# Hybrid encoder step on 8 cores: ring places counted in slot order, low weights made four units ahead, the output projection's third unit split

## Chip, cores and metric

The kernel runs on the eight cores of one Trainium2 chip. Every core executes the same program on its own share of the tokens; the cores don't exchange data. The metric is device time in microseconds (us) of the slowest core, median over the runs.

## What is computed

One layer of a streaming encoder, for a prompt of 1024 frames and 64 new frames of a second stream, all in float32. Cut to what matters here:

```python
h = rms_norm(x, ln_mix_g)
u, vg, q, k, v, gates = split(h @ w_in)
a_out = gmlp_spatial(gelu(u), layer_norm(gelu(vg)), w_s, b_s)
b_out = sliding-window attention(q, k, v, sinks)          # window 128, ALiBi
gate_a, gate_b = split(sigmoid(gates))
merged = gate_a * (a_out @ w_pa) + gate_b * (b_out @ w_pb)
x = x + merged @ w_o
a, val = split(rms_norm(x, ln_ffn_g) @ w_up)
x = x + (gelu(causal_dwconv3(a)) * val) @ w_down
y = rms_norm(x, ln_final_g)
```

D is 1024, the feed-forward width is 2816. Every core needs all weights (about 77 MB of traffic) for its 142 tokens.

## The kernel before

Weights stand in DRAM as a list of slots of 128 x 1024 float32 (512 KB). SP's queue loads them in slot order into a ring of 12 raw buffers `w` (L416). The work is a list of units, one per 128 output features: k, v and vg (early, at higher precision), then u, q, gb, ga, pa, pb and o (8 units each), then pairs a, val (22 of each), then d (8). Each engine walks this list in order in a program written out by hand, and semaphores join them.

A unit is computed in one of two ways, chosen by the table `whole` (L114):

- whole: 8 float32 products of a raw slot (L1195; each is two records in the trace), 142 columns each. The result lies in one PSUM region. The raw buffer is given back when the unit is done.
- split: ScalarE (ACT) copies the slot rounded into `w_hi` (L558, `weight_high`), VectorE (DVE) makes the remainder `w_lo` in bf16 (L780, `weight_low`). TensorE (PE) multiplies `w_hi` with the high and low halves `hl` of the operand side by side (L1175, 284 columns), then `w_lo` with a bf16 copy `b` (L1180). The raw buffer is given back once `w_lo` is made. The two regions of the result are added: ACT copies one to `tmp` (L567) and DVE adds (L794); for o and d DVE adds both itself (L809, L811).

Halves of an operand are made by `high_halves` on ACT (L589 and L590) and `low_halves` on DVE (L772). `w_hi` and `w_lo` are rings of 6. A split slot's place in them, and the count of `w_hi_done` and `w_lo_done` that stands for it, is its index in the list `SPLIT`: `PLACE[n]` (L127). ACT makes the high weight of the slot 5 units ahead at the beginning of a unit (`AHEAD_HI`), DVE the low weight of the slot 3 units ahead (`AHEAD_LO`), before the unit's own work.

The stage around the output projection: in pb, DVE finishes unit m in `combine`, then adds the gated branch to write `merged[m-1]` (L1050) and makes the low half of m-3. The units o read `merged` k by k. Units o0, o1 and o2 are whole, o3 to o7 split. The last three low halves of `merged` (k = 5, 6, 7) are made at the end of o0, o1 and o2, and the last two high halves (k = 6, 7) in ACT's o0 and o1.

The last stage: `SLOTS_OF` gives d0 and d1 their slots in the order in which TensorE uses them, `DOWN_STEPS`:

```python
DOWN_STEPS = [(0, 0), (0, 1), (1, 0), (1, 1), (0, 2), (1, 2)] + [(m, c) ...]
```

Called s+0 to s+5 below: d0 holds s, s+1 and s+4, d1 holds s+2, s+3 and s+5. `SPLIT` is built unit by unit, so before the change its order is s, s+1, s+4, s+2, s+3, s+5, though the weights are made in slot order. The low weight of s+3 (`BEFORE_GATES`) is made by hand in the last val unit, ahead of the last gates; s+4 and what follows come behind the gates, in d0.

Of the kernel before, what the change touches and what calls it, by code (L numbers as in the profile page):

```python
# [32 lines left out]
KT = D // P  # L33
# [48 lines left out]
SLOTS_OF, SLOT_COLS, FREED = [], [], []  # L82
# [30 lines left out]

def whole(kind, m):  # L114

    return {"u": m < 6, "gb": m % 3 == 0, "pa": m == 0, "pb": m in (0, 1, 7), "o": m < 3,
            "a": m < 4 or m > 20, "val": m % 2 == 0 or m < 4 or m > 20}.get(kind, False)


# [2 lines left out]

FACTOR_LATE = 2
WHOLE = [whole(*unit) for unit in UNITS]

SPLIT = [n for unit, mine in enumerate(SLOTS_OF) for n in mine if not WHOLE[unit] and (unit == 0 or mine != SLOTS_OF[unit - 1])]
PLACE = {n: i for i, n in enumerate(SPLIT)}  # L127

BY_TMP = [not WHOLE[n] and UNITS[n][0] not in ("o", "d") for n in range(len(UNITS))]
# [5 lines left out]
RING_EXACT = 5  # L135
SQ = 4
AHEAD_HI = 5
AHEAD_LO = 3


COLS = {}
# [57 lines left out]
def program(nc, xt, xact, wall, cols, rows, ws1, ws2, tabs, cache_kt, cache_v, y_out, k_out, v_out, vn_out, conv_out):  # L199
    with ExitStack() as ctx:  # L200
# [352 lines left out]
        def _(act):  # L553
# [121 lines left out]
            for n in range(EARLY, len(UNITS)):  # L675
                kind, m = UNITS[n]
                if kind == "a" and m:
                    begin_convolution(m - 1)
                if (kind, m) == ("val", FT - 1):
                    begin_convolution(m)  # L680
                for c in slots_ahead(n, AHEAD_HI):
                    weight_high(c)
                if (kind, m) == ("u", 0):
                    gelu_values(2)
                    gelu_values(3)
                if kind == "o" and m:
                    squares(m - 1, x1[:, m - 1, :], x1_ready, sq2_ready, acc2_step)
                if kind == "d" and m:
                    squares(m - 1, x2[:, m - 1, 0:NG], x2_ready, sq3_ready, acc3_step)
                if BY_TMP[n]:  # L690
                    low_region(n)
                elif WHOLE[n] and ( kind in BY_ACT or kind == "val" and m >= FACTOR_LATE):
                    whole_out(n)
                if (kind, m) == ("q", 1):
                    for h in range(2):
                        for i in range(4 * h, 4 * h + 4):
                            act.wait_ge(*out_of(UNIT["u", i]))
                        uh = u[:, 4 * h:4 * h + 4, :]
                        act.activation(uh, uh, ACT.Gelu_apprx_tanh).then_inc(u_gelu, 1)
                if step_at(n, EXP_LAG) is not None:  # L700
                    exponents(step_at(n, EXP_LAG))
                if step_at(n, TURN_LAG) is not None:
                    turned_out(step_at(n, TURN_LAG))
                if kind == "ga" and m in (0, 2):
                    high_halves("a", 2 * m, 2 * m + 4)
                if kind == "pa" and m >= 4:

                    sigmoid(m - 4)
                if kind == "pa" and m in (6, 7):
                    high_halves("o", 4 * (m - 6), 4 * (m - 6) + 4)  # L710

                if kind == "pb" and m >= 2:
                    high_halves("merged", m - 2, m - 1)
                if kind == "o" and m < 2:
                    high_halves("merged", KT - 2 + m, KT - 1 + m)
                if (kind, m) == ("a", 0):
                    squares(KT - 1, x1[:, KT - 1, :], x1_ready, sq2_ready, acc2_step)
                if (kind, m) == ("val", FACTOR_LATE - 1):
                    high_halves("x1n", 0, KT)
                if kind == "a":  # L720
                    if m >= 2:
                        gelu_gate(m - 2)
                    if m >= 4:
                        gated_high(m - 4)
                if (kind, m) == ("d", 4):

                    act.wait_ge(eps_ready, 1)
                    act.activation(root[:, 2:3], eps[:], ACT.Sqrt)
                if (kind, m) == ("val", FT - 1):
                    gelu_gate(FT - 2)  # L730
                    gelu_gate(FT - 1)
                    for f in range(FT - 4, FT):
                        gated_high(f)
# [8 lines left out]
        def _(dve):  # L742
# [266 lines left out]

            for n in range(EARLY, len(UNITS)):  # L1010
                kind, m = UNITS[n]
                for c in slots_ahead(n, AHEAD_LO):
                    if c != BEFORE_GATES:
                        weight_low(c)
                if not (WHOLE[n] and kind in BY_ACT):
                    if kind in ("u", "gb", "ga", "pa"):
                        total(n, LATER[kind][:, m, :])
                    if kind == "q":
                        queries(m)
                if kind == "u":  # L1020
                    layer_norm(*divmod(m, 4))
                if kind == "q":
                    if m == 4:
                        for h in range(2):
                            for t in range(2):
                                gating(h, t)
                    if m == 5:
                        negative_sinks()
                if step_at(n, SHARE_LAG) is not None:
                    shares(step_at(n, SHARE_LAG))  # L1030
                if step_at(n, MAX_LAG) is not None:
                    maxima(step_at(n, MAX_LAG))
                if step_at(n, ATTEND_LAG) is not None:
                    attended(step_at(n, ATTEND_LAG))
                if kind == "ga" and m in (1, 3):
                    low_halves("a", 2 * m - 2, 2 * m + 2)
                if kind == "pa" and m in (6, 7):
                    low_halves("o", 4 * (m - 6), 4 * (m - 6) + 4)
                if kind == "pb":

                    if m % 4 == 0:
                        dve.wait_ge(sig_ready, 3 + m // 4)
                    if m >= 2:

                        dve.wait_ge(source["merged"], m - 1)
                    combine(n, mb[:, m % 2, :], merged[:, m, :], 0, gate_b[:, m, :], ALU.mult, mb_ready)
                    for k in ([m - 1] if m else []) + ([m] if m == KT - 1 else []):
                        dve.wait_ge(mb_ready, k + 1)
                        dve.wait_ge(gated_a, k // 4 + 1)
                        dve.tensor_tensor(merged[:, k, :], mb[:, k % 2, :], pa[:, k, :], ALU.add).then_inc(source["merged"], 1)  # L1050
                    if m >= 3:
                        low_halves("merged", m - 3, m - 2)
                if kind == "o":

                    if m:
                        add_squares(m - 1, sq2_ready, acc2_step, NA)
                    combine(n, x1[:, m, :], mb[:, m % 2, :], 0, xa[:, m, :], ALU.add, x1_ready)
                    if m < 3:
                        low_halves("merged", KT - 3 + m, KT - 2 + m)
                    dve.wait_ge(x1_ready, m + 1)  # L1060
                    dve.tensor_scalar(xn[:, m, :], x1[:, m, :], column("ffn_g", m), None, ALU.mult).then_inc(source["x1g"], 1)
                if (kind, m) == ("a", 0):
                    add_squares(KT - 1, sq2_ready, acc2_step, NA)
                    mean_squares(1, mcol2)
                    factor_rows(1, rstd2[:], rstd2_ready, 1)
                    dve.tensor_tensor(a_op[:], xn[:], rstd2[:].unsqueeze(1).broadcast_to([P, KT, NA]), ALU.mult).then_inc(source["x1n"], KT)
                if (kind, m) == ("a", FACTOR_LATE):
                    low_halves("x1n", 0, KT)
                if kind == "a":
                    gate_row(m)  # L1070
                if kind == "val":
                    value_row(m)
                if (kind, m) == ("val", FT - 1):
                    convolve(FT - 1, 1)
                    convolve(FT - 1, 2)
                    weight_low(BEFORE_GATES)
                    for f in range(FT - 3, FT):
                        gated(f)
                        gated_low(f - 2)
                    gated_low(FT - 2)  # L1080
                    gated_low(FT - 1)
                if kind == "d":

                    if m:
                        add_squares(m - 1, sq3_ready, acc3_step, NG)
                    combine(n, x2[:, m, 0:NG], av[:, m % 2, 0:NG], 0, x1[:, m, HALO:NA], ALU.add, x2_ready)
# [411 lines left out]
```

## Time and profile before

| | us |
|---|---|
| median of 3 runs | 302.68 (302.26 to 303.94) |
| profiled execution, its own time | 300.69 |
| its span on the page, and the cores' spans | 297.9; 294.6 to 298.1 |
| TensorE busy | 285.1 (96%) |
| VectorE busy | 233.2 (78%) |
| ScalarE busy | 193.4 (65%) |
| mean granted TensorE clock, core 0 | 0.992 |

The span runs from the first to the last instruction of one core; 2.8 us of the execution's own time lie around it. Busy shares are means over stages with different limits. The timeline lists records in order of time with the idle time ahead of them and its releaser; PEld is the weight load that runs beside the products, and shows a wait for a weight first.

### The profile page before, as it was taken

The page shows a single profiled execution, that of the slowest core. Times are in us where ns is not written, and L with a number is a line of the kernel's source. Part 1 is how long each engine was busy: PE and PEld are TensorE (multiplying, and loading weights), DVE is VectorE, ACT ScalarE, POOL GpSimd, SP SyncE. Part 2 cuts the span into 40 slices and gives each one's busy share as a digit, 9 for nine tenths or more (in the row PEclk, how much of TensorE's full clock was granted, in tenths as well). Part 3 has the DMA queues.
Part 4 walks back from the last instruction along what each step waited for, and adds up shares of the span by engine and source line. Part 5 has one row for each costly group of instructions (what it writes and reads, how often), then busy time and mean ns, then how long its engine had stood idle before and what let it go on. Part 6 is the DMA issues. An engine that isn't in the chain of part 4 may idle for free. (4 is left out here: it accounts for less than half of the span.)

```text
span 297.9 us, 6657 instructions; the slowest of 8 cores (294.6 to 298.1 us)
## 1 busy us (share of the span) xinstructions
PE 285.1 (96%) x2451; PEld 261.0 (88%) x2451; DVE 233.2 (78%) x546; ACT 193.4 (65%) x395; POOL 44.4 (15%) x76
## 2 busy tenths in 40 slices
PE   7899999999999999999999899999999999999980
PEld 2699888999988888898989899999999999899970
DVE  3575677889878799974798937888999979999921
ACT  3686065558378697668848106988888877787510
POOL 0000260013094240001100000100010001031310
PEclk9999999999999999999999999999999999999995
DMA  6999999999998799179498979999999999996005
GB/s 177 313 343 330 245 343 303 317 314 341 333 308 277 227 288 268 45 220 300 146 289 252 301 238 259 262 297 307 311 308 323 305 277 283 315 317 222 0 0 77
DMA packets 23631, 77.29 MB, mean 259 GB/s; under 512 B 3568, under 2 KB 5008, under 8 KB 23472
## 3 DMA queue, kind: packets, MB, share of 16 engines
q1 hardware_dynamic: 22768, 75.89, 82.8%
q10 hardware_dynamic: 544, 0.29, 0.7%
q0 software_dynamic: 288, 0.70, 0.6%
q8 instruction: 19, 0.31, 0.4%
q14 instruction: 12, 0.10, 0.1%
HBM read 75.59 MB, written 1.27 MB: 258 GB/s over the span
## 5 line engine op out<-in xcount | busy, mean ns | idle before, releaser
L558 ACT ACTIVATE w_hi<-w 128x1024 fp32r<-128x1024 f32 (+1 forms) x101 | 103.5, 1033 | 28.9 <-DMA w<-wall 24.7
L780 DVE TENSOR_TENSOR w_lo<-w,w_hi 128x1024 bf16<-128x1024 f32 (+1 forms) x89 | 106.7, 1213 | 1.2 <-ACT w_hi L558 0.3
L1175 PE MATMUL ps<-hl,w_hi 128*128 128x284 f32 x520 | 84.6, 304 | 1.2 <-DVE hl L772 0.9
L1175 PEld LDWEIGHTS ps<-hl,w_hi 128*128 128x128 f32 x520 | 70.7, 189 | 5.2 <-issue 3.2
L1180 PE MATMUL ps<-b,w_lo 128*128 128x142 bf16 x520 | 44.3, 226 | 0.0
L1180 PEld LDWEIGHTS ps<-b,w_lo 128*128 128x128 bf16 x520 | 32.2, 98 | 4.3
L1195 PE MATMUL ps<-a_op,w 128*128 128x142 f32 x256 | 33.5, 286 | 0.1
L1195 PEld LDWEIGHTS ps<-a_op,w 128*128 128x128 f32 x256 | 31.7, 190 | 0.4 <-issue 0.4
L567 ACT ACTIVATE tmp<-ps 128x142 f32<-128x142 f32 x60 | 17.0, 283 | 20.1 <-PE ps L1180 20.0
L1224 PE MATMUL ps<-ghl,w_hi 128*128 128x280 f32 x176 | 28.5, 303 | 0.6 <-DVE w_lo L780 0.6
L1224 PEld LDWEIGHTS ps<-ghl,w_hi 128*128 128x128 f32 x176 | 23.7, 189 | 0.7 <-DVE w_lo L780 0.7
L1195 PE MATMUL ps<-xn,w 128*128 128x142 f32 x176 | 22.6, 285 | 0.0
L1195 PEld LDWEIGHTS ps<-xn,w 128*128 128x128 f32 x176 | 21.8, 189 | 0.4 <-issue 0.3
L780 DVE TENSOR_TENSOR w_lo_exact<-w,w_hi 128x1024 fp32r<-128x1024 f32 x12 | 15.2, 1286 | 8.4 <-ACT w_hi L558 8.2
L1159 PE MATMUL ps<-w_hi,xg_hi 128*128 128x512 f32 (+1 forms) x56 | 19.4, 347 | 0.0
L1159 PE MATMUL ps<-w_lo_exact,xg_hi 128*128 128x512 f32 (+1 forms) x56 | 19.3, 344 | 0.0
L1159 PE MATMUL ps<-w_hi,xg_lo 128*128 128x512 f32 (+1 forms) x56 | 19.2, 343 | 0.0
L965 DVE SCALAR_TENSOR_TENSOR cv<-a_row,col,cv 128x140 f32<-128x140 f32 x44 | 15.7, 357 | 1.0 <-ACT cv L650 0.8
L650 ACT ACTIVATE cv<-a_row,col 128x140 f32<-128x140 f32 x22 | 10.9, 497 | 8.4 <-DVE a_row L988 8.4
L507 POOL COPY tails<-a_row 128x4 f32<-128x4 f32 x22 | 5.6, 255 | 66.9 <-DVE a_row L988 66.9
L1227 PE MATMUL ps<-gb,w_lo 128*128 128x140 bf16 x176 | 15.0, 225 | 0.0
L1227 PEld LDWEIGHTS ps<-gb,w_lo 128*128 128x128 bf16 x176 | 10.7, 97 | 1.6
(157 smaller groups left out, 402.2 us busy)
## 6 DMA issues: line engine op xcount, KB each, us to landing
w<-wall SPq DMA_DIRECT2D x128, 512.0 KB, 8.6
w<-wall SPq DMA_DIRECT2D x8, 384.0 KB, 8.2
row<-rows SPq DMA_DIRECT2D x1, 1600.0 KB, 23.6
x<-xt SPq DMA_DIRECT2D x4, 384.0 KB, 8.6
xa<-xa SPq DMA_DIRECT2D x1, 568.0 KB, 14.8
w<-ws SPq DMA_DIRECT2D x1, 512.0 KB, 23.0
tab<-tabs SPq DMA_DIRECT2D x1, 384.0 KB, 12.9
y<-u_merged_x SPq DMA_DIRECT2D x2, 140.0 KB, 4.8
```

The lines of the kernel that those rows point to most:

```text
L507: pool.tensor_copy(tails[:, f], ends).then_inc(tail_kept, 1)
L558: act.activation(high_part(n), raw(n), ACT.Copy).then_inc(w_hi_done, 1)
L567: act.activation(tmp[:, i % 3, :], bank(n)[:, NA:2 * NA], ACT.Copy).then_inc(tmp_ready, 1)
L650: act.activation(cv[:, f % DEEP], a_row[:, f % 2, 0:NG], ACT.Identity, bias=column("conv_b", f), scale=column("conv_w", f))\
L780: dve.tensor_tensor(low_part(n), raw(n), high_part(n).bitcast(F32), ALU.subtract).then_inc(w_lo_done, 1)
L965: dve.scalar_tensor_tensor(c, a[:, i:NG + i], column("conv_w", i * FT + f), c, ALU.mult, ALU.add).then_inc(conv_step, 1)
L1159: last = pe.matmul(bank(first + t)[:, 0:width], b[:, k, at:at + P], a(slot)[:, width * (k % per):][:, 0:width], start=k == 0 and i == 0, s ...
L1175: pe.matmul(bank(n)[:, 0:2 * NA], high_part(slot)[:, P * k:P * k + P], hl[:, k].rearrange("p h t -> p (h t)"), start=k == 0, stop=k == KT ...
L1180: last = pe.matmul(bank(n)[:, 0:NA], low_part(slot)[:, P * k:P * k + P], b[:, k, :], start=False, stop=k == KT - 1, skip_group_check=True)
L1195: last = pe.matmul(bank(n)[:, 0:NA], raw(slot)[:, P * k:P * k + P], src[:, k, :], start=k == 0, stop=k == KT - 1)
L1224: pe.matmul(bank(n)[:, 0:2 * NG], high_part(slot)[:, P * (k - k0):P * (k - k0) + P], ghl[:, k].rearrange("p h t -> p (h t)"), start=k == 0 ...
L1227: last = pe.matmul(bank(n)[:, 0:NG], low_part(slot)[:, P * (k - k0):P * (k - k0) + P], gb16[:, k, :], start=False, stop=k == FT - 1, skip_ ...
```

## The change

Four edits:

1. `SPLIT` is sorted, so places and counts go in slot order.
2. `AHEAD_LO` goes from 3 to 4: DVE makes each low weight one unit earlier in its program.
3. o2 is split instead of whole, so ACT makes one more high weight and DVE one more low weight.
4. ACT makes the high halves 6 and 7 of `merged` both in o0. DVE makes the low halves 5 and 6 at the beginning of o0, ahead of the low weight, and 7 at its end.

```diff
-    return {... "pb": m in (0, 1, 7), "o": m < 3,
+    return {... "pb": m in (0, 1, 7), "o": m < 2,
-SPLIT = [n for unit, mine in enumerate(SLOTS_OF) for n in mine if not WHOLE[unit] and (unit == 0 or mine != SLOTS_OF[unit - 1])]
+SPLIT = sorted({n for unit, mine in enumerate(SLOTS_OF) for n in mine if not WHOLE[unit]})
-AHEAD_LO = 3
+AHEAD_LO = 4
 ACT, at the end of its unit:
-                if kind == "o" and m < 2:
-                    high_halves("merged", KT - 2 + m, KT - 1 + m)
+                if (kind, m) == ("o", 0):
+                    high_halves("merged", KT - 2, KT - 1)
+                    high_halves("merged", KT - 1, KT)
 DVE, at the beginning of its unit:
                 kind, m = UNITS[n]
+                if (kind, m) == ("o", 0):
+                    low_halves("merged", KT - 3, KT - 2)
+                    low_halves("merged", KT - 2, KT - 1)
                 for c in slots_ahead(n, AHEAD_LO):
                     if c != BEFORE_GATES:
                         weight_low(c)
 DVE, in a unit o behind combine:
-                    if m < 3:
-                        low_halves("merged", KT - 3 + m, KT - 2 + m)
+                    if m == 0:
+                        low_halves("merged", KT - 1, KT)
```

## Rows read from the trace of the kernel before

**Rows 1.** Page, part 1: busy us, share of the span, instructions

```profile
PE 285.1 (96%) x2451; PEld 261.0 (88%) x2451; DVE 233.2 (78%) x546; ACT 193.4 (65%) x395; POOL 44.4 (15%) x76
```

**Rows 2.** Waits of PEld, whole span: who for whom, us, times, longest

```profile
PEld ps L1175 <- DVE hl L772: 1.1, 1, 1.1
...
PEld ps L1224 <- DVE w_lo L780: 0.7, 1, 0.7
...
PEld ps L1175 <- DVE w_lo L780: 0.7, 2, 0.5
...
PEld ps L1195 <- DVE u_merged_x L1050: 0.3, 1, 0.3
```

**Rows 3.** Chain that ended last: start, us, what; a split and a whole product

```profile
166.39 1.10 PE ps L1175 x8
167.49 0.52 PE ps L1180 x8
...
191.22 1.99 PE ps L1195 x16
```

**Rows 4.** Timeline of PE, 149 to 166: start, us, instruction, idle before

```profile
149.67 1.29 PE L1175 MATMUL ps<-hl,w_hi 128*128 128x284 f32 x8
...
159.00 4.42 PEld L1195 LDWEIGHTS ps<-u_merged_x,w 128*128 128x128 f32 x36 [0.30 <-DVE u_merged_x L1050]
...
163.38 1.17 PE L1175 MATMUL ps<-hl,w_hi 128*128 128x284 f32 x7
...
165.47 0.40 PE L1175 MATMUL ps<-hl,w_hi 128*128 128x284 f32 x1 [0.92 <-DVE hl L772]
```

**Rows 5.** Timeline of DVE, pb2 to o3

```profile
151.36 0.30 DVE L794 TENSOR_TENSOR u_merged_x<-ps,tmp 128x142 f32<-128x142 f32 x1
...
152.35 1.22 DVE L780 TENSOR_TENSOR w_lo<-w,w_hi 128x1024 bf16<-128x1024 f32 x1
...
157.12 0.31 DVE L794 TENSOR_TENSOR u_merged_x<-ps,tmp 128x142 f32<-128x142 f32 x1 [0.58 <-ACT tmp L567]
...
158.12 0.30 DVE L802 TENSOR_TENSOR mb<-ps,gate_b 128x142 f32<-128x142 f32 x1
...
159.29 1.22 DVE L780 TENSOR_TENSOR w_lo<-w,w_hi 128x1024 bf16<-128x1024 f32 x1
...
160.43 0.30 DVE L802 TENSOR_TENSOR o_x<-ps,xa 128x142 f32<-128x142 f32 x1
...
160.88 0.31 DVE L772 TENSOR_TENSOR hl<-u_merged_x,hl 128x142 fp32r<-128x142 f32 x1
...
165.11 0.31 DVE L772 TENSOR_TENSOR hl<-u_merged_x,hl 128x142 fp32r<-128x142 f32 x1
```

**Rows 6.** Timeline of ACT: a high weight in pb6 and the copy behind it

```profile
155.81 1.04 ACT L558 ACTIVATE w_hi<-w 128x1024 fp32r<-128x1024 f32 x1
156.76 0.27 ACT L567 ACTIVATE tmp<-ps 128x142 f32<-128x142 f32 x1
```

**Rows 7.** Timeline, 252 to 257: PE and DVE at the first steps of d

```profile
252.72 1.27 PE L1224 MATMUL ps<-ghl,w_hi 128*128 128x280 f32 x8
252.75 1.22 DVE L780 TENSOR_TENSOR w_lo<-w,w_hi 128x1024 bf16<-128x1024 f32 x1
...
254.31 1.28 PE L1224 MATMUL ps<-ghl,w_hi 128*128 128x280 f32 x8
...
255.65 4.09 DVE L780 TENSOR_TENSOR w_lo<-w,w_hi 128x768 bf16<-128x768 f32 x4
...
256.66 1.30 PE L1224 MATMUL ps<-ghl,w_hi 128*128 128x280 f32 x8 [0.56 <-DVE w_lo L780]
```

**Rows 8.** Windows: us, busy of PE, PEld, DVE, ACT, POOL (records), granted clock, DMA share, GB/s

```profile
190.00:250.00 60.00, 60.00 (x564) 58.34 (x563) 54.66 (x137) 51.37 (x134) 4.41 (x17) 1.00 0.99 306
...
290.00:292.00 2.00, 0.09 (x1) 0.00 (x0) 1.52 (x4) 0.00 (x0) 0.00 (x0) 1.00 0.21 60
292.00:298.00 6.00, 0.00 (x0) 0.00 (x0) 0.00 (x0) 0.00 (x0) 0.00 (x0) 0.62 0.61 76
```

More of the change, by code:

```diff
@@ L114, in whole @@
 def whole(kind, m):
-    return {"u": m < 6, "gb": m % 3 == 0, "pa": m == 0, "pb": m in (0, 1, 7), "o": m < 3,
+    return {"u": m < 6, "gb": m % 3 == 0, "pa": m == 0, "pb": m in (0, 1, 7), "o": m < 2,
             "a": m < 4 or m > 20, "val": m % 2 == 0 or m < 4 or m > 20}.get(kind, False)
```

## The prediction, made before the changed kernel was timed

> **What bounds the kernel now.** I read the busy shares first, then the waits of the weight loads on all cores, then the timeline around each of those waits. TensorE is busy 285.1 us of a span of 297.9 [rows 1], so only its pauses and its work can change the time. The waits say where the pauses are [rows 2]: behind the first few products only four places in the whole span make TensorE wait for something this change touches. 1.1 us for a low half of `merged` (L772), 0.7 us for a low weight in d (L1224), 0.7 us in two pieces for low weights (L1175, units pb5 and pb6), and 0.3 us for `merged` itself in o0 (L1195). All of it is 2.8 us, under 1% of the time, and the other seven cores show the same four places (core 7 with two more waits of the third kind). The rest of the path is product behind product; in the a and val stage TensorE is busy 60.00 of 60 us [rows 8].
>
> The prices of a product come from the chain of waits [rows 3]: a split one 1.10 + 0.52 = 1.62 us, a whole one 1.99 us.
>
> **Step 1: the ring order, in d.** The third step of d starts at 254.31 and the fourth at 256.66, while the second and third are 254.31 - 252.72 = 1.59 apart [rows 7]. So the fourth is late by 256.66 - 254.31 - 1.59 = 0.76 us. It reads slot s+3, whose low weight is the one that DVE starts at 252.75 and has done near 253.9. But it waits for a count that only s+4 brings, since `SPLIT` puts s+4 ahead of s+2; s+4 is the first of the four low weights at 255.65. Sorted, the count is that of s+3, done 2 us before the step can start at 255.90. What is late next is the fifth step (0, 2), at 257.5: it needs s+4 (first of four in 4.09 us from 255.65, so about 256.6) and the last gates, which DVE has finished when it begins these low weights. Neither is late. Term: -0.76 us. Bounds: 0 if the fourth or fifth step meets another wait, -0.76 at most. The high ring is also reused in a new order here; no later step of d waits for a weight [rows 2], and sorting only brings its releases earlier, so I take it at nothing.
>
> **Step 2: low weights one unit earlier, outside pb and o.** DVE does the same work and only the unit in front of which a low weight stands changes. From 190 to 250 DVE is busy 54.66 of 60 us and TensorE never waits [rows 8]. A low weight could now stall DVE if ACT had not yet made its high weight. ACT makes that five units ahead, one unit before, and ahead of the copy `tmp` for which DVE waits in any case, so it is there. At the first split units of the a stage (a3) I expect DVE to wait 1 to 2 us once, where the next product that needs its result is over 4 us away. Taken at 0. If the cover went, one low weight, 1.14 us (159.29 to 160.43) [rows 5], would be the price.
>
> **Step 3: pb and o.** This is where the change adds something, so I replay DVE. `AHEAD_LO` of 4 moves the low weights of pb2 to pb6 to the units pa6 to pb2. DVE's instructions up to the total of pb2 at 151.36 keep their times; only which weight is made differs. Two results:
>
> - The waits in front of pb5 and pb6 vanish, and TensorE arrives at o0 after 149.67 + 3 x 1.62 + 1.99 = 156.5 [rows 3, 4].
> - In pb3 no low weight is left. Its total starts at 152.35, where the low weight of pb6 stood, not 1.14 later [rows 5].
>
> From there a unit takes DVE 0.99 (151.36 to 152.35, its next instruction of the kind). pb4 begins at 153.34. In pb5 ACT now first makes the high weight of o2, 0.95 ahead of the copy (155.81 to 156.76), and DVE takes the copy up 0.36 later (157.12) [rows 5, 6]. ACT can begin with it when it has taken the halves of `merged[2]`, near 153.7, so the total of pb5 starts near 155.0 and not 154.3. Then pb6 has a low weight (o2) in front: 155.0 + 0.99 + 1.14 = 157.1; pb7 has another (o3): 157.1 + 0.99 + 1.14 = 159.25. Before, pb7's product was taken up at 158.12 [rows 5]: 1.13 late. What is queued behind it on DVE is `merged[6]` and `merged[7]`, and o0 waits for those: its weight loads went on at 159.00 [rows 4] and go on at 160.13. So the 0.7 us gained in front of pb5 and pb6 only lengthen the pause in o0, to about 2 us. That is the new wait.
>
> Bounds of this lateness: if ACT's extra high weight doesn't hold up pb5, 158.6, which is 0.5 late; if the gain in pb3 is lost to some other wait of DVE, 2.28 late. I take 1.13, worked from the nearest rows.
>
> Behind o0 the gains follow. The low halves 5 and 6 stand ahead of o0's low weight, 7 behind its combine. The combine comes near 162.0, the half 0.45 later (160.43 to 160.88) [rows 5] and is ready at 162.8. o2, now split and first to read the halves, needs it at its eighth product, 0.97 after its start near 162.6: at 163.6. It fits with 0.8 us to spare; ACT's last high half, now in o0, is done near 161. So:
>
> - late at o0: +1.13
> - o2 split, not whole: 1.62 - 1.99 = -0.37
> - o3's wait is gone. Its eighth product began at 165.47 and would have at 163.38 + 7 x 0.14 = 164.36 [rows 4]; the half it waited for was made from 165.11 [rows 5]: -1.11
>
> Sum of step 3: -0.35 us, with ends -1.0 (0.5 late) and +0.8 (2.28 late). The low weights of o5 to o7 then come with a lead of 3 us or more, and the a stage begins 0.35 earlier with its inputs in time. One more high and low weight are hidden, as ACT has idle time in o and DVE catches up in o4 to o7.
>
> **Sum.** -0.76 - 0.35 = -1.1 us. The profiled execution took 300.69 us and would take 299.6. Its own time lies 2 us below the median of the runs, 302.68; the difference in us carries over: 301.6.
>
> **Rivals.**
>
> - DVE's gain in pb3 is lost, since its chain or ACT's is fuller than my replay: pb7 2.28 late, step 3 at +0.8, together 0.0: 302.7. For it: DVE still waited 0.58 us for ACT at pb6 [rows 5], so ACT is near the path, and gets 1.04 us more there.
> - ACT's extra copy is hidden: step 3 at -1.0, together -1.8: 300.9.
> - The change in d does not take: another wait takes the place of the 0.76 (the gates, say). Only -0.35: 302.3. Against it: 2 us of spare in the counts above.
> - Slower: TensorE's clock. The pause in o0 grows to about 2 us, the longest in the middle of the kernel. If the granted clock fell there from 2.4 to 1.2 GHz and stayed down for o1, o2 and o3 (1.99 + 1.62 + 1.62 = 5.2 us), those would take twice as long: +5.2 - 1.1 = +4.1, or 306.8. It decides once over 1.1 us of products (at full speed) run at the lower clock. Against it: from 290 to 292 TensorE is busy 0.09 us and the granted clock is still 1.00; it falls only in the next window, 0.62 over 292 to 298 [rows 8].
>
> The Trainium skill (TensorE: Matmul & The Clock Gate, HAM oscillation) says that idle gaps between bursts of products can bring the array to half rate, and that the products which follow pay for it. By that rule the pause I predict in o0 is the danger of this change; the end of this trace agrees that the clock falls in idle time, but not after so short a pause.
>
> **How the numbers follow.** Forecast (-0.6 to -1.4) 0.55, extra copy hidden 0.20, pb3 gain lost 0.13, d without effect 0.08, clock 0.04. About 0.5% (1.5 us) is what a measurement of this kernel can tell from no change. Faster by more: most of the second case and the lower edge of the first, 0.26. Slower by more: the clock and a stray run, 0.06. Within: 0.68. The range takes in the ends -1.8 and 0.0, and some 0.4 us that medians of three runs differ by (302.26 to 303.94 here): 300.4 to 303.0.
>
> **What would show it.** Right: no wait of L1224 for a low weight, steps of d 1.59 apart; no wait in front of pb5 and pb6; a pause near 2 us in o0 for `merged`, with pb7's take-up 1.1 us later against pb2's; no wait of o2 or o3 for `hl`. Wrong: a wait of o2 for the last low half; a pause in o0 under 1.5 or over 3 us; a granted clock under 1.00 between 150 and 170; a new wait in the a stage.

## Result and profile after

The changed kernel took 301.16 us, median of 6 runs, beside 302.96 for the kernel before (302.26 to 303.94, also 6). Two of the six, 317.91 and 318.09 us, were in a slow state, in which cores 4 and 5 ran at a mean granted clock of 0.904 or 0.905 and took 315 to 316 us, so the ratio is that of the four others (300.66 to 301.27, median 300.92): 0.9932, 95% interval 0.9909 to 0.9956, or 2.1 us less (1.3 to 2.8). The forecast was 1.1 us less.

The two profiled executions alone would have misled: 300.78 us after, 300.69 before. Part of the reason is in the timeline, below. The page's first part hardly moved against [rows 1]; one more low and one more high weight are in it.

```profile
PE 286.6 (96%) x2451; PEld 262.6 (88%) x2451; DVE 234.1 (78%) x548; ACT 194.8 (65%) x396; POOL 44.5 (15%) x76
```

The waits of the weight loads on core 0 of the kernel after: who for whom, us, times, longest. They answer to [rows 2].

```profile
PEld ps L1199 <- DVE u_merged_x L1054: 2.1, 2, 1.8
...
PEld ps L1179 <- DVE w_lo L781: 0.8, 2, 0.5
```

Of the four waits of before, those for a low half (1.1) and for d's low weight (0.7) are gone. The one for `merged` in o0 has grown from 0.3 to 2.1. The two waits for low weights that stand there now lie at 71 and 82 us, far ahead of pb. The first is of a kind that cores 2, 5 and 7 show in the kernel before too; the second, 0.33 us, is new and on every core.

The timeline of PE on core 0 after: pb2 to o3, and the second to fourth step of d (start, us, instruction, idle time before). It answers to [rows 4, 7].

```profile
149.51 1.29 PE L1179 MATMUL ps<-hl,w_hi 128*128 128x284 f32 x8
...
151.12 1.29 PE L1179 MATMUL ps<-hl,w_hi 128*128 128x284 f32 x8
...
152.74 1.29 PE L1179 MATMUL ps<-hl,w_hi 128*128 128x284 f32 x8
...
156.38 1.97 PE L1199 MATMUL ps<-u_merged_x,w 128*128 128x142 f32 x12
159.93 4.36 PE L1199 MATMUL ps<-u_merged_x,w 128*128 128x142 f32 x20 [1.58 <-DVE u_merged_x L1054]
164.01 1.30 PE L1179 MATMUL ps<-hl,w_hi 128*128 128x284 f32 x8
...
253.79 1.27 PE L1228 MATMUL ps<-ghl,w_hi 128*128 128x280 f32 x8
...
255.37 1.28 PE L1228 MATMUL ps<-ghl,w_hi 128*128 128x280 f32 x8
...
256.96 1.27 PE L1228 MATMUL ps<-ghl,w_hi 128*128 128x280 f32 x8
```

The products of pb follow each other at 1.61 to 1.62 us with no wait, and those of d at 1.58 and 1.59. In o0 TensorE stands still for 1.58 us, and then 20 records of o0 and o1 take 4.36 us. The same 20 records on core 3:

```profile
159.60 2.69 PE L1199 MATMUL ps<-u_merged_x,w 128*128 128x142 f32 x20 [1.58 <-DVE u_merged_x L1054]
162.03 1.31 PE L1179 MATMUL ps<-hl,w_hi 128*128 128x284 f32 x8
```

4.36 - 2.69 = 1.67 us. The windows of core 0 say why (us, busy of PE, PEld, DVE, ACT, POOL, granted clock, DMA share, GB/s):

```profile
156.00:160.00 4.00, 2.33 (x18) 1.91 (x16) 3.75 (x9) 3.17 (x9) 0.00 (x0) 1.00 0.80 246
160.00:162.00 2.00, 2.00 (x11) 2.00 (x12) 2.00 (x6) 1.81 (x5) 0.00 (x0) 0.66 0.36 82
162.00:164.00 2.00, 2.00 (x11) 2.00 (x10) 1.74 (x4) 1.27 (x2) 0.00 (x0) 0.50 0.60 231
164.00:168.00 4.00, 4.00 (x39) 3.86 (x39) 3.35 (x8) 0.65 (x2) 0.00 (x0) 0.99 0.60 131
```

The granted clock fell to the 1.2 GHz level right behind the pause and was back at 2.4 GHz by about 164: 2 x 0.34 + 2 x 0.50 = 1.68 us of full speed lost. Cores 0 and 4 show it; the other six keep 1.00 through the same pause. Core 0 is the slowest core of this execution: 298.7 us, by my estimate 297.0 without the fall (298.7 - 1.67). Then core 7 would be the slowest, with 298.0, beside 298.1 before. So the fall hides 0.7 us of the gain in this pair; the rest is hidden by when each core begins pb and how long its tail is (see Experiments).

VectorE in the same stretch, answering to [rows 5], and the first low weight of the a stage:

```profile
151.25 0.30 DVE L795 TENSOR_TENSOR u_merged_x<-ps,tmp 128x142 f32<-128x142 f32 x1
...
154.79 0.31 DVE L795 TENSOR_TENSOR u_merged_x<-ps,tmp 128x142 f32<-128x142 f32 x1 [0.59 <-ACT tmp L567]
...
155.79 1.22 DVE L781 TENSOR_TENSOR w_lo<-w,w_hi 128x1024 bf16<-128x1024 f32 x1
...
157.92 1.22 DVE L781 TENSOR_TENSOR w_lo<-w,w_hi 128x1024 bf16<-128x1024 f32 x1
159.06 0.30 DVE L803 TENSOR_TENSOR mb<-ps,gate_b 128x142 f32<-128x142 f32 x1
...
189.45 1.23 DVE L781 TENSOR_TENSOR w_lo<-w,w_hi 128x1024 bf16<-128x1024 f32 x1 [1.68 <-ACT w_hi L558]
```

pb5's total waits 0.59 for ACT, the low weights of o2 and o3 stand ahead of the totals of pb6 and pb7, and pb7 is taken up 159.06 - 151.25 = 7.81 us after pb2's total. Before it was 158.12 - 151.36 = 6.76 [rows 5].

### The profile page after: what moved, and what is told of

It reads as the page before. It is cut to its first block, busy times and chain, and to the rows that moved or that the text cites. A ratio compares the mean times of both kernels' runs of the same rounds, so it can differ in the third digit from the quotient of the medians.

```text
span 298.7 us, 6661 instructions; the slowest of 8 cores (294.5 to 298.7 us)
## 1 busy us (share of the span) xinstructions
PE 286.6 (96%) x2451; PEld 262.6 (88%) x2451; DVE 234.1 (78%) x548; ACT 194.8 (65%) x396; POOL 44.5 (15%) x76
## 4 chain that ended last, share of the span: by engine, by line
PE 65%; SPq 12%; DVE 7%; DMA 6%; issue 3%; ACT 3%; POOL 0%; DVEq 0%; ACTq 0%
PE ps L1179 20%; PE ps L1199 16%; PE ps L1184 9%; PE ps L1228 8%; SPq L416 7%; DMA w<-wall 6%; PE ps L1231 4%; DVE w_lo L781 3%; SPq L435 2%; PE ps L1286 2%; PE ps L1327 2%; PE ps L1309 1%; PE ps L1212 1%; PE ps L1269 1%; SPq L433 1%
## 5 line engine op out<-in xcount | busy, mean ns | idle before, releaser
L558 ACT ACTIVATE w_hi<-w 128x1024 fp32r<-128x1024 f32 (+1 forms) x102 | 104.8, 1034 | 30.0 <-DMA w<-wall 26.1
L1179 PE MATMUL ps<-hl,w_hi 128*128 128x284 f32 x528 | 85.5, 304 | 0.3 <-DVE u_merged_x L795 0.3
L1179 PEld LDWEIGHTS ps<-hl,w_hi 128*128 128x128 f32 x528 | 71.8, 189 | 3.7 <-issue 2.8
L1184 PE MATMUL ps<-b,w_lo 128*128 128x142 bf16 x528 | 44.9, 226 | 0.0
L781 DVE TENSOR_TENSOR w_lo_exact<-w,w_hi 128x1024 fp32r<-128x1024 f32 x12 | 14.6, 1241 | 9.3 <-ACT w_hi L558 9.2
```

The lines of the kernel that those rows point to most:

```text
L558: act.activation(high_part(n), raw(n), ACT.Copy).then_inc(w_hi_done, 1)
L781: dve.tensor_tensor(low_part(n), raw(n), high_part(n).bitcast(F32), ALU.subtract).then_inc(w_lo_done, 1)
L1179: pe.matmul(bank(n)[:, 0:2 * NA], high_part(slot)[:, P * k:P * k + P], hl[:, k].rearrange("p h t -> p (h t)"), start=k == 0, stop=k == KT ...
L1184: last = pe.matmul(bank(n)[:, 0:NA], low_part(slot)[:, P * k:P * k + P], b[:, k, :], start=False, stop=k == KT - 1, skip_group_check=True)
```

## Experiments

The runs of one kernel scatter by more than the terms in question, as each core begins pb at its own time (141.4 to 143.4 us before) and the tail behind d takes 8.6 to 11.9 us over all kernels. So beside the times I compare three stretches of each core: from the first product of pb to the first of a pair of a; from there to the first of d; and from there to the end of d's last product with a high weight. Within one kernel these agree on the eight cores to 0.04 us, cores whose clock fell set aside (their first stretch is 1.64 to 1.68 longer, on one core 1.5). The last column counts those.

| kernel | time, us | ratio (95%) | pb to a | a to d | d | sum | against before | clock fell |
|---|---|---|---|---|---|---|---|---|
| before | | | 30.24 | 78.42 | 35.65 | 144.31 | | 0 of 8 |
| change | 300.92 | 0.9932 (0.9909 to 0.9956) | 29.78 | 78.42 | 34.87 | 143.07 | -1.24 | 2 |
| e1, change again | 299.74 | 0.9954 (0.9929 to 0.9978) | 29.77 | 78.42 | 34.87 | 143.06 | -1.25 | 1 |
| e2, ring order alone | 300.35 | 0.9968 (0.9949 to 0.9986) | 30.24 | 78.42 | 34.87 | 143.53 | -0.78 | 0 |
| e3, change, o2 whole | 298.82 | 0.9910 (0.9882 to 0.9937) | 28.95 | 78.42 | 34.87 | 142.24 | -2.07 | 0 |
| e4, change, pause filled | 299.30 | 0.9926 (0.9897 to 0.9956) | 29.77 | 78.42 | 34.87 | 143.06 | -1.25 | 0 |
| e5, e3 and o3's low weight later | 297.23 | 0.9895 (0.9878 to 0.9913) | 27.91 | 78.82 | 34.87 | 141.60 | -2.71 | 0 |
| e6, halves alone | 299.28 | one run | 29.04 | 78.88 | 35.64 | 143.56 | -0.75 | 0 |
| e7, lead of four alone | 300.27 | one run | 30.15 | 78.42 | 35.27 | 143.84 | -0.47 | 0 |
| e8, change, longer pause | 302.68 | one run | 30.91 | 78.42 | 34.87 | 144.20 | -0.11 | 5 |
| e9, change, old ring order | 300.72 | one run | 29.78 | 78.42 | 35.27 | 143.47 | -0.84 | 4 |
| e10, change, lead of three | 299.84 | one run | 30.42 | 79.02 | 34.87 | 144.31 | 0.00 | 0 |

e1 to e4 ran on one chip beside the kernel before at 301.46, e5 to e10 on another at 300.37; the times of single runs say little beside these. The ratios are not quotients of the medians shown, and differ from them by up to 0.001.

**e1: the change again**, on the chip of e2 to e4.

> The changed kernel again, on the same chip as the next three. Theory P (pause): the change moves TensorE's end by -0.76 us in d and -0.35 us in o on every core, and on the cores whose granted clock falls behind the pause in o0 it gives 1.67 us back (cores 0 and 4 in the profiled run after the change). So each run should have cores in two groups, and the slowest core is now and then one of the second group: ratio to before 0.994 to 1.000. Rival S (start): the cores differ by when their first weights land, the clock plays no part in the slowest core's time: ratio 0.9963, all cores alike behind pb.

Measured: 0.9954, 1.4 us less (0.7 to 2.1), the same stretches, one core with a fall.

**e2: the ring order alone.**

```diff
 # kernel before, with only
+SPLIT = sorted({n for unit, mine in enumerate(SLOTS_OF) for n in mine if not WHOLE[unit]})
```

> The kernel before with sorted places and counts alone. Theory P: the fourth step of d starts 1.59 us after the third instead of 2.35, nothing else moves: -0.76 us, ratio 0.9975. Rival (the count was not what the step waited for): the step still waits for a low weight or for the gates, ratio 1.000.

The third and fourth step of d, timeline of PE:

```profile
254.61 1.28 PE L1224 MATMUL ps<-ghl,w_hi 128*128 128x280 f32 x8
...
256.20 1.27 PE L1224 MATMUL ps<-ghl,w_hi 128*128 128x280 f32 x8
```

They are 1.59 apart with no wait, and only d is shorter, by 0.78. The step was late for the count, not for its weight.

**e7 and e9: the lead of four alone, and the change with the old order of the ring.**

```diff
 # e7, kernel before with only
+AHEAD_LO = 4
 # e9, the change with
+SPLIT = [n for unit, mine in enumerate(SLOTS_OF) for n in mine if not WHOLE[unit] and (unit == 0 or mine != SLOTS_OF[unit - 1])]
```

> The kernel before with only the low weights made four units ahead. The waits in front of pb5 and pb6 (0.7 us) go, but one low weight now stands in front of pb7's product, where pb3 lost one, so merged comes when it came: the 0.7 us turn into a pause of 0.8 to 1.0 us in o0, o3 waits as before, first product of pb to first of a 30.2 us. If the waits in front of pb5 and pb6 were on the path, 29.5 us.

> The changed kernel with the places and counts of the kernel before, so only the ring order undone. The run with the low weights four ahead alone showed 0.37 us of wait in d's fourth step, half of before's 0.76, as the low weights in d came earlier too. If that is what the other edits leave, the fourth step of d starts 1.95 us after the third and the end is 0.4 us later than the changed kernel; if the ring order alone carries the term, 2.35 us and 0.76 us. The pause in o0 is that of the change, 2.1 us: a fall of the clock on 0 to 4 of 8 cores, 1.7 us each.

The third and fourth step of d in e7:

```profile
254.07 1.28 PE L1224 MATMUL ps<-ghl,w_hi 128*128 128x280 f32 x8
...
256.03 1.29 PE L1224 MATMUL ps<-ghl,w_hi 128*128 128x280 f32 x8 [0.17 <-DVE w_lo L780]
```

1.96 apart in e7 and in e9, so 0.37 late and not 0.76. With a lead of four the wrong count comes 0.39 us sooner. The two edits remove the same wait: the lead takes 35.65 - 35.27 = 0.38 of it, the order the other 0.40, or all of it where it is alone. At o0, e7 shows the trade without the other edits: the two waits of pb vanish, so that o0 starts 14.03 instead of 14.82 us after pb's first product, and o0 then pauses 0.79.

**e6: the halves alone.**

```diff
 # kernel before, with only edit 4
+                if (kind, m) == ("o", 0):
+                    low_halves("merged", KT - 3, KT - 2)
+                    low_halves("merged", KT - 2, KT - 1)
```

> The kernel before with only the last high and low halves of merged moved into o0 (o2 whole, old ring order, low weights three units ahead). If o3 waited for the place of the last low half in VectorE's program, its wait of 1.1 us goes and nothing else changes: first product of pb to first of a 30.24 - 1.11 = 29.1 us, less than the whole change's 29.78. If the half is late for another reason (its sum, ScalarE's copy), 30.2.

The timeline of PE of core 0, o0 to o2, o3, and the first pair of a:

```profile
156.85 6.35 PE L1199 MATMUL ps<-u_merged_x,w 128*128 128x142 f32 x48
162.94 1.29 PE L1179 MATMUL ps<-hl,w_hi 128*128 128x284 f32 x8
...
172.94 2.69 PE L1212 MATMUL ps<-xn,w 128*128 128x142 f32 x20 [0.20 <-DVE xn L1065]
```

o3 has all its halves: its eight records stand together. 30.24 - 29.04 = 1.20 us is gained in o, and 0.46 given back at the first pair of a, where the operand `xn` of the last unit o is now what comes last. The change doesn't show that wait.

**e10: the change with a lead of three.**

```diff
 # the change, with
+AHEAD_LO = 3
```

> The changed kernel with the low weights three units ahead as before. The waits of 0.7 us in front of pb5 and pb6 are back, and the pause in o0 is shorter by as much (1.3 to 1.4 us), as VectorE's chain to merged holds the same five low weights behind pb0: first product of pb to first of a 29.8 us as in the change, d as in the change. If the lead of four units gains on the path, 30.5 us. With the shorter pause no fall of the clock, if the length of the pause decides.

I expected a shorter pause and the same stretch as in the change. It is 0.64 longer, o0 pauses for the same 1.58, and 0.60 more is lost at the first pair of a, again by a wait for `xn`. VectorE's timeline says why:

```profile
150.87 0.30 DVE L795 TENSOR_TENSOR u_merged_x<-ps,tmp 128x142 f32<-128x142 f32 x1
...
155.64 0.30 DVE L795 TENSOR_TENSOR u_merged_x<-ps,tmp 128x142 f32<-128x142 f32 x1 [0.58 <-ACT tmp L567]
...
157.18 0.31 DVE L795 TENSOR_TENSOR u_merged_x<-ps,tmp 128x142 f32<-128x142 f32 x1 [0.46 <-ACT tmp L567]
...
159.31 0.30 DVE L803 TENSOR_TENSOR mb<-ps,gate_b 128x142 f32<-128x142 f32 x1
```

Two totals wait for ACT's copy, which stands behind high weights in ACT's program, and pb7 is taken up 159.31 - 150.87 = 8.44 us after pb2's total, 0.63 later than in the change. So the lead of four is worth 144.31 - 143.07 = 1.24 us inside the change, as much as all of its gain. My reading of the rows: an early low weight fills time that VectorE otherwise spends waiting for ACT (here 0.58 + 0.46, in the change 0.59). That is 0.45 of the 0.63; no run isolates it.

**e3: the change with o2 whole, as before.**

```diff
 # the change, with
+    return {... "o": m < 3,
```

> The changed kernel with the third unit of the output projection whole again: one low weight less ahead of pb7's product on VectorE, one high weight less on ScalarE. Theory P: VectorE takes up pb7 about 1.1 us earlier against pb2, the pause in o0 halves to about 1 us, o2 costs 0.37 us more: -0.75 us against the changed kernel on a core without a fall of the clock, and no fall at all, so up to -2.4 us on a core that had one. Rival (the split of o2 is what gains): +0.4 us against the changed kernel.

The timeline of PE of core 0 in o0:

```profile
157.22 1.62 PE L1199 MATMUL ps<-u_merged_x,w 128*128 128x142 f32 x12
159.64 4.63 PE L1199 MATMUL ps<-u_merged_x,w 128*128 128x142 f32 x36 [0.80 <-DVE u_merged_x L1054]
```

The pause is 0.80, not 1.58, no clock fell, and pb to a is 0.83 shorter than in the change. VectorE in the same stretch:

```profile
152.09 0.30 DVE L795 TENSOR_TENSOR u_merged_x<-ps,tmp 128x142 f32<-128x142 f32 x1
...
158.76 0.30 DVE L803 TENSOR_TENSOR mb<-ps,gate_b 128x142 f32<-128x142 f32 x1
```

pb7 is taken up 158.76 - 152.09 = 6.67 us after pb2's total, 7.81 - 6.67 = 1.14 sooner than in the change: the price of one low weight. So splitting o2 doesn't pay: its product is 0.37 shorter, but its low weight stands ahead of pb6's total.

**e4 and e8: does the pause bring the clock down?** In e4, 7 products of zeros that compute nothing fill the pause. In e8 a second subtraction into a buffer that nobody reads stands ahead of pb7's total.

```diff
 # e4: PE, o0, ahead of the operand's wait
+                    if n == UNIT["o", 0] and k in FILL:          # FILL = {5: 1, 6: 6}
+                        idle_products(FILL[k], mix_bank)
 # e8: DVE, pb7
+                            dve.tensor_tensor(bias[...], raw(c), high_part(c).bitcast(F32), ALU.subtract)
                         weight_low(c)
```

> The changed kernel with seven idle products of zeros, 512 columns each, put into o0 ahead of its sixth and seventh k, where TensorE pauses: some 1.5 us of activity in a pause of 2.1 us, and no other change. Theory P: no core shows a granted clock under 1.00 between 156 and 168 us; cores end as those of the changed kernel without a fall, the slowest core 0 to 1.7 us earlier. Rival S: the same falls and the same time as the changed kernel, or later by the idle products where they don't fit the pause (up to 0.3 us).

> The changed kernel with one more subtraction of the size of a low weight in front of pb7's product on VectorE, its result written to a dead tile. If VectorE's chain is what o0 waits for, o0 goes on 1.14 us later and the pause grows from 2.1 to about 3.2 us: first product of pb to first of a 29.78 + 1.14 = 30.9 us where the clock stays, and if the pause is what makes the clock fall, more cores show a fall (3 of 16 profiled cores did with the pause of 2.1 us, none of 24 with shorter ones), each 1.7 us more. Rival (the falls have nothing to do with the pause): no more falls than in the change, 0 to 3 of 8.

The timeline of PE in e4, core 0:

```profile
155.98 1.97 PE L1202 MATMUL ps<-u_merged_x,w 128*128 128x142 f32 x12
157.79 1.46 PE L1113 MATMUL ps<-zeros 128*128 128x512 bf16 x6
159.53 2.69 PE L1202 MATMUL ps<-u_merged_x,w 128*128 128x142 f32 x20 [0.29 <-DVE u_merged_x L1055]
```

and in e8, core 4:

```profile
156.44 1.96 PE L1202 MATMUL ps<-u_merged_x,w 128*128 128x142 f32 x12
161.12 4.36 PE L1202 MATMUL ps<-u_merged_x,w 128*128 128x142 f32 x20 [2.71 <-DVE u_merged_x L1057]
```

e4 has the same stretches, as its products end before the operand comes, and no core falls. In e8 the pause is 2.71 us, the stretch 1.13 longer, and 5 of 8 cores fall: the 20 records take 4.36 on three of them, 4.13 and 4.21 on the other two. Over all kernels, by the wait of the weight loads in o0:

| wait in o0, us | kernels | cores whose clock fell |
|---|---|---|
| up to 1.1 | before, e2 to e7 (e4 filled) | 0 of 56 |
| 1.8 to 1.9, on six cores in one piece | e10 | 0 of 8 |
| 2.1 in two pieces | change, e1, e9 | 7 of 24 |
| 3.2 in two pieces | e8 | 5 of 8 |

Falls came only behind the longer waits, and filling the pause leaves none (0 of 8 where 2 or 3 would have been likely); the counts of e4 and of e10 alone are too small to prove anything.

**e5: o2 whole, and o3's low weight behind the last `merged`.** e3 still has one low weight, that of o3, ahead of pb7's total. Here it is made at the beginning of o0, behind the low halves 5 and 6.

```diff
 # the change with "o": m < 3, HELD = SLOTS_OF[UNIT["o", 3]][0], and on DVE
                 if (kind, m) == ("o", 0):
                     low_halves("merged", KT - 3, KT - 2)
                     low_halves("merged", KT - 2, KT - 1)
+                    weight_low(HELD)
                 for c in slots_ahead(n, AHEAD_LO):
-                    if c != BEFORE_GATES:
+                    if c not in (BEFORE_GATES, HELD):
```

> As the run with o2 whole, and the low weight of o3 made at the beginning of o0 behind the last sums of merged instead of ahead of pb7's product. If VectorE's chain up to merged is what o0 waits for, the pause of 0.8 us that is left in o0 goes: first product of pb to first of a 28.95 - 0.8 = 28.1 to 28.2 us (before 30.24, the change 29.78), d as in the change (-0.78): -2.9 us against before, ratio 0.990. If ScalarE's copies are what is late next, 28.5 to 28.9 and the pause stays at 0.3 us or more.

The timeline of PE of core 2, o0 to o2 and the first pair of a:

```profile
156.81 5.99 PE L1201 MATMUL ps<-u_merged_x,w 128*128 128x142 f32 x48
...
170.68 4.50 PE L1214 MATMUL ps<-xn,w 128*128 128x142 f32 x32
```

All 48 records of o0, o1 and o2 stand together at 3 x 1.99 us, without a pause. pb to a is 1.04 shorter than in e3, and 0.40 comes back behind it, where the weight load of the first pair waits for `xn`; I had not expected that, so the sum is -2.71 and not -2.9. The time is 297.23 us, 0.9895 (0.9878 to 0.9913) of the kernel before. By the sum of the stretches that is 1.47 better than the change and 0.64 better than e3; the intervals of the ratios of e3 and e5 overlap.

## Why the prediction was right, and where it was not

- **The order of work.** Pauses of TensorE were the place to look. a to d stayed at 78.42 on every core, and the change acts where it was said to act. The 1.24 us per core lie near the 1.1 forecast, and 1.1 lies within the intervals of one of the two measurements (0.7 to 2.1) and just outside the other (1.3 to 2.8). How much of 2.1 is more than 1.24 can't be settled: starts of pb and tails scatter by 2 to 3 us. That the total came out near the forecast is in part luck: the falls of the clock, which it leaves out, are in some of the runs.
- **Step 1, d: -0.76, measured -0.78.** Right in size and, alone (e2), in cause. Inside the change, half of it would have come from the lead of four without the order (e7, e9), which the prediction didn't see: it replayed that edit in pb and not in d.
- **Step 2: taken at 0, held from a to d.** VectorE waits 1.68 us for a high weight at a3, as foreseen, and TensorE doesn't. Ahead of pb, the new wait of a weight load at 82 us (0.33) costs nothing either: from the first split product of u to the first of pb the quickest cores take 78.96 us before and 78.97 after.
- **Step 3: -0.35, measured 29.78 - 30.24 = -0.46.** The waits ahead of pb5 and pb6 went, ACT's extra high weight held pb5 back, pb7 came 7.81 - 6.76 = 1.05 late (predicted 1.13), and o2 and o3 don't wait for a half. The term that was mis-sized is this lateness, by 0.08; it makes up most of the 0.11 between the sums. What I did not draw from my own sum is that the edits of step 3 work against each other: without o2's split the same stretch gives -1.29 (e3).
- **The rivals on the gain.** pb3's gain was not lost, ACT's extra copy was not hidden (0.59 us at pb5), d took effect.
- **The clock: this step failed.** I gave it 0.04 and a price of 5.2 us on all of o1 to o3. A granted clock under 1.00 between 150 and 170 was one of my own signs of being wrong, and it showed. The fall came on 3 of the 16 profiled cores of the change, at 1.65 to 1.68 us each and not 5.2, since the clock was back before o2 began (164 on core 0). My argument, that [rows 8] show 1.00 over 290 to 292 with TensorE all but idle, spoke of one core's end and could not exclude it. The Trainium skill (TensorE: Matmul & The Clock Gate, HAM oscillation) says that idle gaps between bursts of products, when long enough, bring the array to half rate and that the next products pay; the 20 records at 4.36 instead of 2.69 agree, behind 1.58 us without a product. As only the slowest core counts, a fall on one core in eight can be enough to take the gain from a run.

## What to carry to other kernels

A wait removed in front of a consumer is a gain only if the operand behind it comes earlier too: replay the producing engine's program up to the last operand, and put ahead of that operand nothing that can wait (e5 is the change with that done). Weigh a pause not only at its length: behind pauses of 1.6 to 2.7 us a part of the cores ran the next products at half clock, 12 of the 40 whose products paused that long. When the terms are about 1 us and runs scatter by more, compare stretches between fixed products on every core.

## What the runs showed that was not expected

- The clock fell behind the same pause on some cores and not on others: 7 of 24 with 2.1 us in two pieces, 5 of 8 with 3.2, none of 8 with 1.8 to 1.9. What decides it on a core is open.
- A fall costs nearly the same each time but one: 1.64 to 1.68 us (once 1.51), whether the pause was 1.58 or 2.71 us long.
- A lead one unit longer, which moves no work off VectorE, was worth 1.24 us inside the change (e10) and 0.47 without the other edits (e7).
